# Mixture of experts on one Trainium2 core: three places for split expert weights, waits counted in blocks, one set of table look-ups a block, and hidden rows transposed between the gate/up halves

## The chip, the cores and the metric

The kernel runs on one core of one Trainium2 chip. The metric is the device time of one execution in microseconds; the median of three runs stands for the kernel.

## What is computed

One layer of a diffusion backbone for 512 latent tokens and 256 context tokens of width 1024: modulated RMSNorm, a combined input projection, three mixers (neighbourhood attention, short convolution, gated linear attention), their merge and output projection, and then a mixture of experts, which is where the change is. All in float32. Of the reference the part that matters:

```python
scores = sigmoid(h @ w_router)                   # 512 x 64
# of 8 groups of experts the best 4, of their experts the best 8 per token
gate_w = scores[eidx] / sum * 2.5
for each block (tok, w, e):                       # tokens sorted by expert, padded to blocks
    xb  = h_pad[tok]
    hid = silu(xb @ w_gate[e]) * (xb @ w_up[e])   # 1024 -> 256, twice
    acc[tok] += (hid @ w_down[e]) * w             # 256 -> 1024
shared = (silu(h @ ws_gate) * (h @ ws_up)) @ ws_down
x = x + gt2 * (shared + routed)
out = rmsnorm(x) * g_final
```

There are 64 experts with hidden width 256, each token goes to 8 of them, and the kernel uses blocks of 128 tokens. Which experts get tokens, and how many blocks each has, is known only when the router has run.

## The kernel before

**Precision by splitting.** The kernel splits each operand of the large products in two float32r tiles: ScalarE copies it rounded (`mhi`, `xT_hi`, `hT2_hi`, "hi") and VectorE subtracts that from the original (`mlo`, `xT_lo`, `hT2_lo`, "lo"). A product is then three matmuls (`mm3`, lines 231 to 233): hi by hi, lo by hi, hi by lo.

**The block loop.** The stage runs over blocks b of 128 rows, each belonging to one expert. Each engine has its own loop (`steps`): the first six steps written out, then pairs of steps in a loop on the device, then the ends. In its step m an engine works on several blocks at different points (`block_of` gives the block that lies `back` steps behind):

- GpSimd gathers the rows of block m (L1424) and scatters the results of block m-4 (L1661).
- SP loads expert weights (`load`, issues at L1408 and L1411): the gate/up halves 0 and 1 for block m, each 512 KB of gate and 512 KB of up, and the down weights (1 MB) for block m-1.
- TensorE transposes the rows of block m (`turn_rows`, L1792, 8 transposes), then the hidden rows of block m-2 (`turn_hidden`, L1802, 2), then does the gate and up projections of block m-1 (`gate_up`, 24 matmuls in two halves of 12) and the down projection of block m-2 (`down`, 12).
- ScalarE splits the transposed rows (`rows_hi`, L1701) and hidden rows (`hidden_hi`, L1709), empties half of the result of block m-3 into `ysb` (L1717), splits the two halves of gate/up weights of block m (`hi`, L1684), applies Silu for block m-1 (L1692) and splits the down weights of block m-1.
- VectorE does the same in the same order for the low parts (`rows_lo` L1756, `hidden_lo` L1763, result L1771, `lo` L1741), and multiplies Silu by up (`hidden`, L1749, writes `mhid`).

All order between engines is by semaphores; each engine works through its own list strictly in order.

**Places.** The split weights of an expert take six tiles: three of `mhi` (gate/up half 0, half 1, down) and three of `mlo`. There are two such places. A raw weight lands where its low part will stand (`wraw` and `mlo` are the same memory). A block whose expert is the same as the block's before (a repeat) loads and splits nothing. For a new expert SP waits until the place is free, piece by piece: half 0 until half 0 of gate/up of the last block that used the place is done (`gu0_done`), half 1 until all of gate/up is done (`gu_done`), the down weights until its down projection is done (`dn_done`):

```python
with sp.If(n > 2):
    sp.wait_ge((gu0_done, gu_done, dn_done)[pc], before)
```

**The table.** Expert, place, and the numbers to wait for are computed on the chip into `blktab`, a row per kind and a column per block. `look(eng, row, b, most)` (L1385) reads one entry into a register of an engine. SP reads `T_NEW` at each of its three calls of `load`, and `T_EXPERT`, `T_COUNT` and `T_BEFORE` in each for a new expert. ScalarE and VectorE read `T_NEW` three times a block and `T_FILLS` or `T_COUNT` for each split; TensorE reads `T_COUNT` and `T_PLACE` at the head of `gate_up` and again of `down`.

**Around the loop.** Before it, VectorE copies the eight tiles of the shared expert's down projection from PSUM to `shacc` (L1592), and a block barrier ends that part. After it, a last part loads the scattered rows back (`yb`, L1871, eight loads of 2 MB), sums them by weight on VectorE (L1921) and TensorE, multiplies by `gt2`, adds `x1`, and does the last norm. `x1`, `shacc` and `gt2` stay in SBUF during the loop.

Of the kernel before, what the change touches and what calls it, by code (L numbers as in the profile page):

```python
# [6 lines left out]
P = 128  # L7
D = 1024
# [107 lines left out]
def build(nc, x, c, ctx, c_ctx, w_mod, b_mod, g_norm1, g_norm2, w_in, na_rpb, w_branch_na, conv_w, w_branch_sc,  # L116
# [24 lines left out]
    with es:  # L141
# [1068 lines left out]
        h2_dram = dram("h2_dram", [SEQ, D])  # L1210
        with nc.Block() as block:
# [76 lines left out]
        blktab = at("blktab", [1, 6, P], 4, I32)  # L1288
        T_EXPERT, T_NEW, T_COUNT, T_FILLS, T_BEFORE, T_PLACE = range(6)
# [15 lines left out]
        def pk(name, shape, kb):  # L1305
# [27 lines left out]
        mhi = at("mhi", [P, 6, 2048], 104, R)  # L1333
        mlo = at("mlo", [P, 6, 2048], 152, R)
        wraw = at("wraw", [P, 6, 2048], 152)
# [12 lines left out]
        wland = [sem(f"expert_landed{i}") for i in range(6)]  # L1348
        mhi_done, mlo_done = ([sem(f"ex_{n}{pc}") for pc in range(3)] for n in ("hi", "lo"))
        (gu0_done, idx_done, idx_seen, xT_t, xT_hid, xT_lod,  # L1350
         gu_done, silud, mhidd, hT_t, hT_hid, hT_lod, dn_done, y_a, y_d, slot_done, xg_zero, place_free) = (sem(n) for n in (
             "ex_half_used idx_col idx_seen ex_xT ex_xT_hi ex_xT_lo "
             "ex_gate_up ex_silu ex_hid ex_hidT ex_hidT_hi ex_hidT_lo ex_down y_act y_dve slot_col ex_x_zero ex_place_free".split()))
# [37 lines left out]
        def load(sp, i, u, back, k, pc):  # L1391

            b, par, there = block_of(i, u, back, k)
            if not there:
                return
            new = look(sp, T_NEW, b, 2)
            for place in range(2):
                with sp.If(new == place + 1):
                    e, n, before = (look(sp, row, b, most) for row, most in ((T_EXPERT, NE - 1), (T_COUNT, NE), (T_BEFORE, NBLK)))
                    s = 3 * place + pc  # L1400
                    with sp.If(n > 2):

                        sp.wait_ge((gu0_done, gu_done, dn_done)[pc], before)
                        sp.sem_inc(place_free, 1)
                    if pc < 2:
                        for g, w in enumerate((w_exp_gate, w_exp_up)):
                            src = w[0][DS(e, 1)].rearrange("a (p c) f -> p (a c f)", p=P)[:, 4 * FF * pc:4 * FF * (pc + 1)]
                            sp.dma_start(wraw[:, s, 4 * FF * g:4 * FF * (g + 1)], src).then_inc(wland[s], 16)  # L1408
                    else:
                        src = w_exp_down[0][DS(e, 1)].rearrange("a (p c) n -> p (a c n)", p=P)  # L1410
                        sp.dma_start(wraw[:, s], src).then_inc(wland[s], 16)  # L1411
# [15 lines left out]
        with nc.Block() as block:  # L1427
            @block.sync
            def _(sp):
# [12 lines left out]
                for u in range(2):  # L1442
                    load(sp, 0, u, 0, None, 0)
                    load(sp, 0, u, 0, None, 1)
                    load(sp, 0, u, 1, None, 2)
# [29 lines left out]
            def _(dve):  # L1475
# [74 lines left out]
                dch(dve, dve.tensor_reduce(col(T_COUNT), isbegun[:, :], AX.X, ALU.add))  # L1550
                dve.tensor_scalar(col(T_BEFORE), late8[:, 1:2], 1.0, 0.0, ALU.subtract, ALU.max)
                dve.scalar_tensor_tensor(out=half[:, 1:2], in0=late8[:, 0:1], scalar=1.0, in1=iota[:, 0:1], op0=ALU.subtract, op1=ALU.is_equal)
                dch(dve, dve.tensor_scalar(half[:, 0:1], col(T_COUNT), 0.5, 0.75, ALU.mult, ALU.subtract))
                dch(dve, dve.tensor_scalar(half[:, 0:1], half[:, 0:1], ROUND, ROUND, ALU.add, ALU.subtract))
# [81 lines left out]
        with nc.Block() as block:  # L1636
# [36 lines left out]
            def _(act):  # L1673
                def hi(i, u, back, k, pc):

                    b, par, there = block_of(i, u, back, k)
                    if not there:
                        return
# [51 lines left out]
            def _(dve):  # L1730
                def lo(i, u, back, k, pc):

                    b, par, there = block_of(i, u, back, k)
                    if not there:
                        return
# [270 lines left out]
```

## Time and profile before

| | |
|---|---|
| median of 3 runs | 1917.76 us (1916.39 to 1926.83) |
| profiled execution | 1918.38 us |
| its span on the core | 1916.4 us |
| TensorE busy | 1644.7 us, 86% |
| VectorE busy | 1052.4 us, 55% |
| ScalarE busy | 789.4 us, 41% |
| DMA share of SP's queue | 42.3% |
| expert weight loads | 104 of gate, 104 of up, 52 of down |

### The profile page before, as it was taken

```text
span 1916.4 us, 31851 instructions
## 1 busy us (share of the span) xinstructions
PE 1644.7 (86%) x7656; PEld 1316.0 (69%) x7657; DVE 1052.4 (55%) x1287; ACT 789.4 (41%) x1008; POOL 354.4 (18%) x316
## 2 busy tenths in 40 slices
PE   3898999977889889999768799989988988899844
PEld 1787888844657768888557677777777766777631
DVE  2527852223654342243356666775766777667738
ACT  3315641234533222222121355665655666455600
POOL 1000000000000000000010234543444454434420
PEclk9898999977899989999889899998999999999977
DMA  8221112204232312323321567886777788767737
GB/s 332 83 66 29 35 53 66 88 28 154 80 98 96 110 45 90 108 88 109 143 73 59 169 210 249 296 294 229 254 279 261 269 293 294 258 237 236 246 129 286
DMA packets 118118, 312.56 MB, mean 163 GB/s; under 512 B 39542, under 2 KB 41854, under 8 KB 109344
## 3 DMA queue, kind: packets, MB, share of 16 engines
q1 hardware_dynamic: 97824, 276.28, 42.3%
q0 software_dynamic: 20224, 35.37, 5.3%
q8 instruction: 40, 0.66, 0.1%
q14 instruction: 30, 0.25, 0.0%
HBM read 309.47 MB, written 40.81 MB: 183 GB/s over the span
## 5 line engine op out<-in xcount | busy, mean ns | idle before, releaser
L1741 DVE TENSOR_TENSOR mlo<-wraw,mhi 128x2048 fp32r<-128x2048 f32 x156 | 356.0, 2291 | 154.7 <-ACT mhi L1684 153.7
L1684 ACT ACTIVATE mhi<-wraw 128x2048 fp32r<-128x2048 f32 x156 | 297.0, 1917 | 140.9 <-DMA wraw<-in_w_exp_up_dram 67.0
L226 DVE TENSOR_TENSOR wlo<-raw,whi 128x2048 fp32r<-128x2048 f32 x51 | 116.6, 2291 | 308.7 <-ACT whi L218 308.7
L231 PE MATMUL PS<-mhi,xT_hi 128*128 x544 | 232.2, 427 | 52.3 <-issue 29.6
L218 ACT ACTIVATE whi<-raw 128x2048 fp32r<-128x2048 f32 x51 | 97.5, 1913 | 369.6 <-PE PS L233 367.2
L233 PE MATMUL PS<-mlo,xT_hi 128*128 x544 | 224.6, 413 | 0.0
L232 PE MATMUL PS<-mhi,xT_lo 128*128 x544 | 223.7, 411 | 0.0
L1661 POOL DMA_INDIRECT y_dram<-ysb,slotcur x68 | 115.9, 1705 | 385.0 <-DVE ysb L1771 380.4
L231 PE MATMUL PS<-hT_hi,whi 128*128 128x512 f32 x416 | 164.6, 396 | 14.0 <-PEq L1024 6.1
L231 PEld LDWEIGHTS PS<-mhi,xT_hi 128*128 128x128 f32 x544 | 110.4, 203 | 82.0 <-issue 60.1
L232 PE MATMUL PS<-hT_hi,wlo 128*128 128x512 f32 x416 | 163.8, 394 | 0.0
L233 PE MATMUL PS<-hT_lo,whi 128*128 128x512 f32 x416 | 163.7, 393 | 0.0
L1424 POOL DMA_INDIRECT xg<-h_dram,idxcur x68 | 117.4, 1727 | 58.2 <-POOL idxcur L1421 58.2
L233 PEld LDWEIGHTS PS<-mlo,xT_hi 128*128 128x128 f32 x544 | 109.1, 200 | 25.2
L232 PEld LDWEIGHTS PS<-mhi,xT_lo 128*128 128x128 f32 x544 | 110.1, 202 | 22.3
L231 PE MATMUL PS<-mhi,hT_hi 128*128 x272 | 106.0, 390 | 1.1 <-DVE hT_lo L1763 1.1
L233 PE MATMUL PS<-mlo,hT_hi 128*128 x272 | 106.4, 391 | 0.0
L232 PE MATMUL PS<-mhi,hT_lo 128*128 x272 | 105.8, 389 | 0.0
L231 PEld LDWEIGHTS PS<-hT_hi,whi 128*128 128x128 f32 x416 | 79.5, 191 | 31.9 <-DVE wlo L226 6.5
L1701 ACT ACTIVATE xT_hi<-PS 128x512 fp32r<-128x512 f32 x136 | 73.4, 592 | 67.0 <-PE PS L1792 65.8
L1756 DVE TENSOR_TENSOR xT_lo<-PS,xT_hi 128x512 fp32r<-128x512 f32 x136 | 87.2, 683 | 14.5 <-ACT xT_hi L1701 14.5
L233 PEld LDWEIGHTS PS<-hT_lo,whi 128*128 128x128 f32 x416 | 79.2, 190 | 16.8
(354 smaller groups left out, 2955.9 us busy)
## 6 DMA issues: line engine op xcount, KB each, us to landing
wraw<-in_w_exp_gate_dram SPq DMA_DIRECT2D x104, 512.0 KB, 4.4
wraw<-in_w_exp_up_dram SPq DMA_DIRECT2D x104, 512.0 KB, 5.5
wraw<-in_w_exp_down_dram SPq DMA_DIRECT2D x52, 1024.0 KB, 5.4
raw<-in_w_in_dram SPq DMA_DIRECT2D x36, 1024.0 KB, 5.0
wmr<-in_w_mod_dram SPq DMA_DIRECT2D x32, 512.0 KB, 4.2
yb<-y_dram SPq DMA_DIRECT2D x8, 2048.0 KB, 10.2
wm<-in_w_mod_dram SPq DMA_DIRECT2D x8, 1024.0 KB, 14.8
raw<-in_w_branch_gla_dram SPq DMA_DIRECT2D x4, 1024.0 KB, 4.9
```

Of the source, the lines that this page charges most:

```text
L218: act.activation(whi[:, i % NSPLIT], raw[:, i % NRAW], ACT.Copy).then_inc(hi_done, 1)
L226: dve.tensor_tensor(wlo[:, i % NSPLIT], raw[:, i % NRAW], whi[:, i % NSPLIT].bitcast(F), ALU.subtract)\
L231: pe.matmul(o, ahi, bhi, start=start, stop=False)
L232: pe.matmul(o, alo, bhi, start=False, stop=False)
L233: return pe.matmul(o, ahi, blo, start=False, stop=stop)
L1424: pool.indirect_dma_start(xg[:, par, :], None, h2_dram, bass.IndirectOffsetOnAxis(ap=idxcur[:, par:par + 1], axis=0), bounds_check=SEQ - 1 ...
L1661: pool.indirect_dma_start(y_dram, bass.IndirectOffsetOnAxis(ap=slotcur[:, par:par + 1], axis=0), ysb[:, par, :], None, bounds_check=SEQ * ...
L1684: act.activation(mhi[:, s, :], wraw[:, s], ACT.Copy).then_inc(mhi_done[pc], 1)
L1701: act.activation(xT_hi[:, par, 4 * h:4 * h + 4, :], PS[:, 2 + h, :], ACT.Copy).then_inc(xT_hid, 1)
L1741: dve.tensor_tensor(mlo[:, s, :], wraw[:, s, :], mhi[:, s, :].bitcast(F), ALU.subtract).then_inc(mlo_done[pc], 1)
L1756: dve.tensor_tensor(xT_lo[:, par, 4 * h:4 * h + 4, :], PS[:, 2 + h, :], xT_hi[:, par, 4 * h:4 * h + 4, :].bitcast(F), ALU.subtract).then_i ...
```

## The change

- There are three places (`NPL = 3`) in place of two: `mhi`, `mlo` and `wraw` have nine tiles each. They take the memory of `x1`, `shacc` and `gt2`. So the shared expert's result is multiplied by `gt2` and added to `x1` ahead of the loop, `x1` is stored to DRAM (`x1_dram`), ScalarE waits for that store before the second block's split, and the last part reads `xsh` (the stored `x1`) and `gt2` back.
- SP loads all three pieces of a new expert together in step b, after one wait: `dn_done` up to the first block of the expert two before it (`T_BEFORE` now takes the third latest expert begun). 
- `mhi_done` and `mlo_done` count blocks: for a repeat ScalarE and VectorE increment them without a split, so the others wait for b + 1 and need no `T_COUNT`.
- Each engine looks its entries up once a block: SP `T_NEW`, `T_EXPERT`, `T_BEFORE`; ScalarE `T_NEW`, `T_FILLS`; VectorE `T_NEW`; TensorE `T_SLOT`, at the head of a step.
- The order inside a step: ScalarE and VectorE split half 0 first, then the rows and hidden rows, then half 1, (result), Silu or its product, and the down weights of the same block. TensorE transposes the hidden rows between the two halves of gate/up.
- ScalarE empties both halves of the result; VectorE none.

The three `body` functions below are those of ScalarE, VectorE and TensorE, in this order.

```diff
-        def load(sp, i, u, back, k, pc):
+        def load(sp, i, u, k):
...
-            new = look(sp, T_NEW, b, 2)
-            for place in range(2):
+            new = look(sp, T_NEW, b, NPL)
+            for place in range(NPL):
                 with sp.If(new == place + 1):
-                    e, n, before = (look(sp, row, b, most) for row, most in ((T_EXPERT, NE - 1), (T_COUNT, NE), (T_BEFORE, NBLK)))
-                    s = 3 * place + pc
-                    with sp.If(n > 2):
-                        sp.wait_ge((gu0_done, gu_done, dn_done)[pc], before)
+                    e, before = look(sp, T_EXPERT, b, NE - 1), look(sp, T_BEFORE, b, NBLK)
+                    with sp.If(before > 0):
+                        sp.wait_ge(dn_done, before)
                         sp.sem_inc(place_free, 1)
+                    for pc in range(3):
+                        s = 3 * place + pc
...
-                dve.tensor_scalar(col(T_BEFORE), late8[:, 1:2], 1.0, 0.0, ALU.subtract, ALU.max)
+                dve.tensor_scalar(col(T_BEFORE), late8[:, NPL - 1:NPL], 1.0, 0.0, ALU.subtract, ALU.max)
...
-                    dve.tensor_copy(shacc[:, t, 512 * h:512 * h + 512], PS[:, tile["bank"], :]).then_inc(emptied["D"], 1)
+                    dve.tensor_tensor(shacc[:, t, half_cols], PS[:, tile["bank"], :], gt2[:, half_cols], ALU.mult).then_inc(emptied["D"], 1)
+                    dve.wait_ge(emptied["D"], tile["nth"])
+                    dve.tensor_tensor(x1[:, t, half_cols], x1[:, t, half_cols], shacc[:, t, half_cols], ALU.add).then_inc(x1f, 1)
...
+                def hi(b, new, fills, pc):
+                    for place in range(NPL):
                         with act.If(new == place + 1):
                             s = 3 * place + pc
+                            act.wait_ge(wland[s], fills * (32 if pc < 2 else 16))
                             act.activation(mhi[:, s, :], wraw[:, s], ACT.Copy).then_inc(mhi_done[pc], 1)
+                    with act.If(new == 0):
+                        act.wait_ge(mhi_done[pc], b)
+                        act.sem_inc(mhi_done[pc], 1)
...
                 def body(i, u, k):
+                    b, par, there = block_of(i, u, 0, k)
+                    if there:
+                        new, fills = look(act, T_NEW, b, NPL), look(act, T_FILLS, b, NE)
+                        if isinstance(b, int) and b == 1:
+                            act.wait_ge(x1_out, 16)
+                        hi(b, new, fills, 0)
                     rows_hi(i, u, k)
                     hidden_hi(i, u, k)
+                    if there:
+                        hi(b, new, fills, 1)
                     result(i, u, k)
-                    hi(i, u, 0, k, 0)
-                    hi(i, u, 0, k, 1)
                     silu(i, u, k)
-                    hi(i, u, 1, k, 2)
+                    if there:
+                        hi(b, new, fills, 2)
...
-                def body(i, u, k):
+                def body(i, u, k):
+                    b, par, there = block_of(i, u, 0, k)
+                    if there:
+                        new = look(dve, T_NEW, b, NPL)
+                        lo(b, new, 0)
                     rows_lo(i, u, k)
                     hidden_lo(i, u, k)
-                    result(i, u, k)
-                    lo(i, u, 0, k, 0)
-                    lo(i, u, 0, k, 1)
+                    if there:
+                        lo(b, new, 1)
                     hidden(i, u, k)
-                    lo(i, u, 1, k, 2)
+                    if there:
+                        lo(b, new, 2)
...
                 def body(i, u, k):
+
+                    before = last_slot[0] if u and k is None else slot_of(i, u, 2, k)
+                    slot = last_slot[0] = slot_of(i, u, 1, k)
                     turn_rows(i, u, k)
+                    gate_up(i, u, k, slot, 0)
                     turn_hidden(i, u, k)
-                    gate_up(i, u, k)
-                    down(i, u, k)
+                    gate_up(i, u, k, slot, 1)
+                    down(i, u, k, before)
...
+                        sp.dma_start(gt2[:, :], bass.AP(tensor=rows_dram.tensor, offset=3 * D, ap=[[0, P], [1, D]])).then_inc(gf_in, 16)
+                    if n == 1:
+                        sp.dma_start(xsh[:, :, :], x1_dram.rearrange("(t p) d -> p t d", p=P)).then_inc(xsh_in, 16)
```

## Rows read from the trace of the kernel before

**Rows 1.** Table by stretches: busy us of each engine (count), clock, DMA share, GB/s

```profile
1089.35:1811.98 722.63, 647.87 (x2992) 535.62 (x2991) 502.18 (x475) 425.54 (x476) 308.09 (x256) 0.96 0.76 260
...
1853.10:1916.40 63.30, 28.61 (x48) 11.05 (x48) 53.87 (x52) 4.60 (x8) 11.53 (x16) 0.74 0.76 307
```

**Rows 2.** Table by stretches, ScalarE's line 1701 (`xT_hi`) alone

```profile
1089.30:1812.00 722.70, 70.18 (x130) 0.96 0.76 260
```

**Rows 3.** Timeline of TensorE: start us, length us, line, operation, idle before

```profile
1402.72 1.04 PE L1792 MATMUL PS<-ident,xg 128*128 128x128 f32 x8
...
1412.05 1.04 PE L1792 MATMUL PS<-ident,xg 128*128 128x128 f32 x8
1415.61 0.50 PE L1802 MATMUL PS<-ident,mhid 128*128 128x128 f32 x2 [2.52 <-DVE mhid L1749]
...
1418.03 0.63 PE L232 MATMUL PS<-mhi,xT_lo 128*128 x1
1418.46 0.63 PE L233 MATMUL PS<-mlo,xT_hi 128*128 x1
```

**Rows 4.** Timeline of TensorE: last matmul of one down projection, first and last of another

```profile
1100.04 0.40 PE L233 MATMUL PS<-mlo,hT_hi 128*128 x1
...
1424.69 0.39 PE L231 MATMUL PS<-mhi,hT_hi 128*128 x1
...
1427.18 0.40 PE L233 MATMUL PS<-mlo,hT_hi 128*128 x1
```

**Rows 5.** Timeline of SP's queue: issues of down weight loads

```profile
1540.47 0.34 SPq L1411 DMA_DIRECT2D wraw<-in_w_exp_down_dram  x1
...
1552.91 0.34 SPq L1411 DMA_DIRECT2D wraw<-in_w_exp_down_dram  x1
...
1627.94 0.34 SPq L1411 DMA_DIRECT2D wraw<-in_w_exp_down_dram  x1
```

**Rows 6.** Line 1385 (`look`) on SP, 1537.1 to 1541: min/median/max ns, first, last start

```profile
L1385 SPq TENSOR_LOAD <-blktab x4: 263/264/273, 1537.4 to 1539.6; - x4
```

**Rows 7.** Waits of SP's queue, 1515 to 1646: us in total, times, longest

```profile
SPq L1404 <- PE PS L233: 3.1, 1, 3.1
```

**Rows 8.** Table by stretches, ScalarE's line 1684 (`mhi`) alone

```profile
1200.80:1306.80 106.00, 50.03 (x27) 0.94 0.83 284
1339.00:1371.10 32.10, 15.00 (x9) 0.95 0.72 245
1382.00:1427.40 45.40, 20.53 (x12) 0.96 0.80 278
...
1515.00:1646.20 131.20, 61.02 (x33) 0.95 0.83 282
...
1743.60:1812.00 68.40, 32.37 (x18) 0.95 0.76 259
```

**Rows 9.** Timeline of SP's queue: three issues

```profile
1100.68 0.35 SPq L1411 DMA_DIRECT2D wraw<-in_w_exp_down_dram  x1
...
1416.66 0.35 SPq L1408 DMA_DIRECT2D wraw<-in_w_exp_gate_dram  x1
...
1436.50 0.34 SPq L1408 DMA_DIRECT2D wraw<-in_w_exp_gate_dram  x1
```

**Rows 10.** Timeline of ScalarE: two splits that waited for their loads

```profile
1422.41 1.92 ACT L1684 ACTIVATE mhi<-wraw 128x2048 fp32r<-128x2048 f32 x1 [0.61 <-DMA wraw<-in_w_exp_up_dram]
...
1444.84 1.92 ACT L1684 ACTIVATE mhi<-wraw 128x2048 fp32r<-128x2048 f32 x1 [2.59 <-DMA wraw<-in_w_exp_up_dram]
```

**Rows 11.** Timeline of VectorE: splits of rows, hidden rows and weights

```profile
1419.05 1.28 DVE L1756 TENSOR_TENSOR xT_lo<-PS,xT_hi 128x512 fp32r<-128x512 f32 x2
1420.25 0.41 DVE L1763 TENSOR_TENSOR hT_lo<-PS,hT_hi 128x256 fp32r<-128x256 f32 x1
...
1424.36 2.30 DVE L1741 TENSOR_TENSOR mlo<-wraw,mhi 128x2048 fp32r<-128x2048 f32 x1 [0.23 <-ACT mhi L1684]
```

**Rows 12.** Groups of VectorE's instructions: busy us, mean ns, idle before

```profile
L1592 DVE COPY shacc<-PS 128x512 f32<-128x512 f32 x8 | 5.5, 692 | 4.8 <-PE PS L233 4.8
```

More of the change, by code:

```diff
@@ L1284, in build @@
         tokidx = at("tokidx", [P, NBLK], 202.5, U32)
-        blktab = at("blktab", [1, 6, P], 4, I32)
-        T_EXPERT, T_NEW, T_COUNT, T_FILLS, T_BEFORE, T_PLACE = range(6)
+        blktab = at("blktab", [1, 5, P], 4, I32)
+        T_EXPERT, T_NEW, T_FILLS, T_BEFORE, T_SLOT = range(5)
+        NPL = 3
         blkcol = at("blkcol", [P, 8], 203.5)
@@ L1554, in _ @@
[L1554 to L1558 removed]
+                dch(dve, dve.tensor_reduce(half[:, 0:1], isbegun[:, :], AX.X, ALU.add))
@@ L1617, in _ @@
                 pe.wait_ge(blk_done, 1)
-                for row in range(6):
+                for row in range(5):
                     mm = pe.matmul(PS[0:1, B_CT if row < 4 else B_RK, row % 4 * P:(row % 4 + 1) * P], blkcol[:, row:row + 1], ident[:, :],
@@ L1639, in body @@
                 def body(i, u, k):
[L1640 to L1643 removed]
+                    load(sp, i, u, k)
+                steps(sp, body, 0, first=2)
             @block.gpsimd
@@ L1673, in _ @@
             def _(act):
[L1674 to L1678, printed above, removed]
-                    new = look(act, T_NEW, b, 2)
-                    for place in range(2):
+                def hi(b, new, fills, pc):
+                    for place in range(NPL):
                         with act.If(new == place + 1):
                             s = 3 * place + pc
-                            act.wait_ge(wland[s], look(act, T_FILLS, b, NE) * (32 if pc < 2 else 16))
+                            act.wait_ge(wland[s], fills * (32 if pc < 2 else 16))
                             act.activation(mhi[:, s, :], wraw[:, s], ACT.Copy).then_inc(mhi_done[pc], 1)
+                    with act.If(new == 0):
+                        act.wait_ge(mhi_done[pc], b)
+                        act.sem_inc(mhi_done[pc], 1)
                 def silu(i, u, k):
@@ L1730, in _, with lo @@
             def _(dve):
[L1731 to L1735, printed above, removed]
-                    new = look(dve, T_NEW, b, 2)
-                    for place in range(2):
+                def lo(b, new, pc):
+                    for place in range(NPL):
                         with dve.If(new == place + 1):
                             s = 3 * place + pc
-                            dve.wait_ge(mhi_done[pc], look(dve, T_COUNT, b, NE))
+                            dve.wait_ge(mhi_done[pc], b + 1)
                             dve.tensor_tensor(mlo[:, s, :], wraw[:, s, :], mhi[:, s, :].bitcast(F), ALU.subtract).then_inc(mlo_done[pc], 1)
+                    with dve.If(new == 0):
+                        dve.wait_ge(mlo_done[pc], b)
+                        dve.sem_inc(mlo_done[pc], 1)
                 def hidden(i, u, k):
```

123 lines of the change are left out of this document (63 added, 60 removed).

## Prediction

> **What bounds the kernel now.** I read the 40 slices of the page first: from about 1090 to 1812 us TensorE is busy nine tenths and the DMA engines seven to eight tenths, on every slice, so no share of busy time names the limit. I then cut that stage out with the table by stretches [rows 1]: the block loop of the mixture of experts runs 722.63 us, and [rows 2] count 130 halves of `xT_hi` in it, that is 65 blocks (two halves each), 11.1 us a block.
>
> The timeline of TensorE shows what a block costs when nothing is late [rows 3]: from one set of row transposes (L1792) to the next 9.33 us. 65 x 9.33 = 606 us, so 116 us of the stage are waits. The second interval in the same rows shows one: after the transposes at 1412.05 TensorE sits 2.52 us until `mhid` is there, then reads its table again, and its next matmuls start 0.43 us apart (1418.03, 1418.46) instead of 0.23 (1424.69 to 1427.18, eleven steps [rows 4]). That is the lower of the two clocks, 1.2 in place of 2.4 GHz, after an idle stretch of some 4 us.
>
> Why is `mhid` late? The queue of SP answers it. Where every block brings a new expert, [rows 5] show the issue of successive `w_exp_down` loads at 1540.47, 1552.91 ... 1627.94: seven steps, 12.5 us each. In 131 us of that run SP waited for a semaphore 3.1 us in all [rows 7]. What fills it is the table: each of the three `load` calls of a new expert's block looks up four entries, and [rows 6] show four such TENSOR_LOADs between 1537.4 and 1539.6, a step of (1539.6 - 1537.4) / 3 = 0.7 us, 2.5 to 2.9 us a call. Three calls give 8 us, and the rest of the 12.5 is branches, waits and the five issues. So in runs of new experts SP's look-ups are the bound, not TensorE and not the DMA engines, which are at 0.83 [rows 8].
>
> How much of the stage is such a run? [Rows 8] count `mhi`, three for each new expert, in stretches between row transposes: 27, 9, 12, 33 and 18, that is runs of 9, 3, 4, 11 and 6 blocks that all bring a new expert. The stretch of 9 occurs three times (1339.0, 1470.5 and 1679.6; the first is shown), so there are seven runs with 39 blocks. Elsewhere at least one block in three reuses the expert before it.
>
> **The change, part by part.** *SP* now looks up three entries a new block instead of twelve (`T_NEW`, `T_EXPERT`, `T_BEFORE`), and issues all five loads together. 3 x 0.7 + five issues at about 0.45 = 4.4 us, plus branches, against 12.5. SP stops being the bound; taken alone this is worth up to the 116 us.
>
> *The wait of that load* is what counts against it. Before, half 0 of the gate/up weights of block b waited for `gu0_done` of block b-2 and half 1 for `gu_done`, the middle and near the end of TensorE's step b-1. Now everything waits for `dn_done` to reach the start of the expert two back. If blocks b-2, b-1 and b are three different experts, that start is b-2, so the load waits for the down projection of block b-3, the last thing in TensorE's step b-1 (TensorE does down of block m-2 in its step m). The third place gives no lead there: it is filled at the beginning of step b. If one of the last two experts has a second block, the wait ends a whole step (9.33 us) earlier.
>
> *The order on ScalarE and VectorE* closes this into a loop. In step b, `hi(b, 0)` now stands first on ScalarE, ahead of `rows_hi(b)` and `hidden_hi(b-2)`; `lo(b, 0)` stands first on VectorE, ahead of `rows_lo(b)` and `hidden_lo(b-2)`. They wait for the load of block b. Down of block b-2 waits for `hidden_lo(b-2)`, and the load of block b+1 waits for that down projection. The length of one turn, from rows of before [rows 4, 9 to 11]:
> - end of the down projection (1100.04 + 0.40) to the issue behind its wait (1100.68): 0.24
> - issue of the gate half (1416.66) to the start of `mhi` that waited for its pair (1422.41): 5.75
> - `mhi` to the start of `mlo` (1424.36): 1.95; `mlo`: 2.30
> - two `xT_lo` (1419.05 to 1420.25): 1.20; `hT_lo`: 0.41; hand-over about 0.05
> - together 11.9 us at which down of block b-2 can start. TensorE has finished its rest of the step after 9.33 - 2.9 = 6.4 us, so it sits some 5 us, no less than in [rows 3], where slow matmuls followed. Down takes 2.9 us at the full clock (1424.69 to 1427.58). In [rows 3] eight steps were slow, of which one is shown; eight such steps of 0.2 us more make it 4.5. I take 4.5.
> - one turn: 16.4 us (14.8 at the full clock).
>
> So in a run of n new experts, n - 2 blocks take 16.4 us where they now take about 11.9 (131.2 / 11, [rows 8]). The seven runs give 7 + 1 + 2 + 9 + 1 + 1 + 4 = 25 such blocks. A look by the DMA engines themselves: a block in a run keeps them busy 0.83 x 11.9 = 9.9 us, so 16.4 is not their limit.
>
> The page "DMA: Bandwidth & Descriptors" of the Trainium skill (Anatomy of one DMA) puts a DMA at about 2.0 us plus bytes over 436 GB/s. For the 1 MB of a gate/up pair that would be an estimate of 4.4 us instead of the 5.75 of the trace, a turn of 15.0 and 35 us less in the sum; the trace's own figure is used.
>
> *The other 40 blocks.* Their loads are issued a step or more ahead, SP has time, and what cost TensorE time is removed or moved: `look` of `T_COUNT` and `T_PLACE` ahead of the gate/up matmuls (now ahead of the row transposes, under the down matmuls), and `turn_hidden` now comes after half of gate/up, 12 x 0.23 = 2.7 us later, which covers the 2.52 us stall of [rows 3]. ScalarE has per new block 3 x 1.9 (`mhi`), 1.1, 0.4, 0.4 and now both halves of `ysb`, 1.2: 8.8 us, below 9.33; VectorE 3 x 2.3, 1.2, 0.4, 0.4: 8.9. I put these blocks at 9.33. If that cover is too thin they cost up to 10.8, the mean outside the two long runs now ((722.6 - 106.0 - 131.2) / 45): 40 x 1.5 = 60 us more, taken only in part at the upper end. Waits counted in blocks and the extra `If`s cost TensorE nothing; repeated blocks get an increment in place of a split.
>
> *Before the loop* the eight copies of the shared expert (0.692 us each, [rows 12]) become a multiply and an add of the same width on VectorE, about 1.45 us with the wait between them, against 6 x 0.227 = 1.36 us for the six matmuls of a tile: VectorE ends some 1.5 us later, and the block barrier with it. The first `mlo` ahead of `xT_lo` adds as much: +3. Storing `x1` (2 MB) is issued there and waited for before the second expert; by then the first one's three splits have taken 6 us, so I count 0 and 3 us at the most. *After it*, `gt2` and `xsh` add 2.6 MB ahead of the third part of `yb`. At the 307 GB/s of that stage [rows 1] that is 8.5 us if the DMAs set its pace, and nothing if their idle 0.24 x 63 us takes it. VectorE is busy 53.9 of 63.3 us there, so both are near: +4. That the first of five sums becomes a multiply, and that the table has a row less and some small operations more, I count at nothing.
>
> **Sum.** 25 x 16.4 + 40 x 9.33 = 410 + 373 = 783 us, against 722.6: +60.6; with +3 and +4, +68. The profiled execution took 1918.38 us (span 1916.4), 0.6 above the median of the runs shown. Forecast 1986 us, 3.5% slower. 0.5%, about 10 us, is what a measurement of this kernel can tell from no change.
>
> **Rivals.**
> 1. *The same loop, short.* TensorE keeps its clock in down, and the pair lands as fast as a single 1 MB load (0.35 us less): turn 14.45, 25 x 14.45 + 373 = 734, in all 1937. For it: the eight slow steps are read from one place. Against: TensorE idles no less here than there. Up to 1960 with part of it.
> 2. *The same loop, long.* The pair issued at 1436.50 was used only at 1444.84, 8.3 us later [rows 9, 10], with a gather and a scatter of rows beside it; each block has one of each. Turn 19.0: 848, in all 2051. For a few blocks this will be so, for all of them I doubt it, because at a slower pace they have more room.
> 3. *Faster: the third place does give the lead.* If the loads of a run came early enough, the 25 blocks would go at the pace of the DMA engines, 9.9 us: 248 + 373 = 621, in all 1824. It decides from a turn below (722.6 - 7 - 373) / 25 = 13.7 us on. For it: SP, the present bound, is freed. Against: the chain above has no term that the third place shortens, and its three biggest ones are measured. "Best Practices" of the Trainium skill's page "Trainium Kernel Development and Optimization" asks to double-buffer so that DMA overlaps compute; by that rule a third buffer can only help, which is this case.
> 4. *Gain and loss cancel*, a turn between 13.3 and 14.1: within 10 us of before.
>
> **Chances.** Forecast (1965 to 2020) 0.60; rival 1 0.13; rival 2 0.11; rival 3 0.13; rival 4 0.03. The range 1935 to 2030 takes in the forecast, rival 1 nearly whole and the lower part of rival 2, about 0.8; its own range is 1965 to 2020. Faster 0.13, same 0.03, slower 0.84.
>
> **What would show it.** In the profile after, intervals between row transposes near 9.3 us for blocks with a repeat among the last three, and near 16 us in the runs; in these TensorE idle for about 5 us ahead of down, released by `hT_lo`, with slow matmuls in down; `mhi` of half 0 waiting for its load and `hT_hi` behind it; SP waiting for down instead of reading its table; a lower DMA share in the runs, about 0.6. I am wrong if the first load of a run's block is issued before down of block b-3 ends, or if `hT_lo` of block b-2 runs ahead of `mlo` of block b; and the other blocks fail if they show waits for `mlo` or `mhid` of a microsecond or more.

## The result, and the profile after

The changed kernel takes 2035.85 us (median of 4 executions, 2035.25 to 2036.32) against 1919.21 us for the kernel before on the same chip: a ratio of 1.060 [1.057, 1.063], 6% slower. The forecast was 1986 us with a range to 2030. Its sign and its mechanism came, its size fell short by 50 us, and the time lies above the range.

The table by stretches of the kernel after, for the block loop, one block of a run of new experts, and the last stage (columns as in [rows 1]):

```profile
1093.35:1925.70 832.35, 667.87 (x2992) 545.33 (x2992) 469.22 (x413) 451.73 (x540) 291.66 (x256) 0.89 0.63 224
1635.39:1652.42 17.03, 11.37 (x48) 9.05 (x46) 8.55 (x7) 8.11 (x9) 4.87 (x4) 0.80 0.59 213
1972.00:2034.50 62.50, 30.21 (x48) 11.50 (x48) 46.12 (x44) 4.60 (x8) 7.46 (x12) 0.75 0.79 323
```

The loop grew from 722.63 us [rows 1] to 832.35: 109.7 of the 118 us. TensorE does the same 2992 matmuls, now at a mean clock of 0.89 of full (before 0.96), with the DMA engines at 0.63 (before 0.76): all of them idle more. The loop begins 4.0 us later (1093.35 against 1089.35), and what follows it takes 108.8 us against 104.4. 109.7 + 4.0 + 4.4 = 118.1, and the profiled spans differ by 2034.5 - 1916.4 = 118.1.

Where the 109.7 us lie is read from TensorE's timeline, by the starts of the row transposes (L1800, before L1792). First two blocks of the quiet kind, then the first of the nine blocks that the forecast counted in the long run, and the first one behind that run:

```profile
1102.82 0.38 PE L1800 MATMUL PS<-ident,xg 128*128 128x128 f32 x2
1112.18 1.04 PE L1800 MATMUL PS<-ident,xg 128*128 128x128 f32 x8
...
1582.58 0.60 PE L1800 MATMUL PS<-ident,xg 128*128 128x128 f32 x4
...
1738.17 1.04 PE L1800 MATMUL PS<-ident,xg 128*128 128x128 f32 x8
```

An undisturbed block takes 9.36 us. These nine blocks take (1738.17 - 1582.58) / 9 = 17.3 us each. Over the whole loop the 25 blocks it named take 441.2 us, 17.65 each (before 11.8 at the same places, and 12.5 when each place is taken one block later, where the slow blocks of that kernel lie), the shortest 16.82, and no other block takes more than 12.4; the other 40 take 391.2 us, 9.78 each.

One turn of such a block, in the timelines of SP's queue, ScalarE, VectorE and TensorE (start us, length us, idle before in brackets):

```profile
1290.77 0.33 SPq L1412 DMA_DIRECT2D wraw<-in_w_exp_gate_dram  x1
...
1308.17 0.34 SPq L1412 DMA_DIRECT2D wraw<-in_w_exp_gate_dram  x1
```

```profile
1297.29 1.91 ACT L1686 ACTIVATE mhi<-wraw 128x2048 fp32r<-128x2048 f32 x1 [8.88 <-DMA wraw<-in_w_exp_up_dram]
1299.10 1.07 ACT L1706 ACTIVATE xT_hi<-PS 128x512 fp32r<-128x512 f32 x2
1300.06 0.39 ACT L1714 ACTIVATE hT_hi<-PS 128x256 fp32r<-128x256 f32 x1
```

```profile
1299.23 2.29 DVE L1750 TENSOR_TENSOR mlo<-wraw,mhi 128x2048 fp32r<-128x2048 f32 x1 [8.49 <-ACT mhi L1686]
1301.44 1.28 DVE L1768 TENSOR_TENSOR xT_lo<-PS,xT_hi 128x512 fp32r<-128x512 f32 x2
1302.63 0.41 DVE L1775 TENSOR_TENSOR hT_lo<-PS,hT_hi 128x256 fp32r<-128x256 f32 x1
```

```profile
1290.14 0.39 PE L233 MATMUL PS<-mlo,hT_hi 128*128 x1
...
1303.31 0.79 PE L231 MATMUL PS<-mhi,hT_hi 128*128 x1 [6.13 <-ACT ysb L1723]
1303.90 0.63 PE L232 MATMUL PS<-mhi,hT_lo 128*128 x1
1304.33 0.63 PE L233 MATMUL PS<-mlo,hT_hi 128*128 x1
...
1307.54 0.40 PE L233 MATMUL PS<-mlo,hT_hi 128*128 x1
```

Down ends at 1290.53, the gate half is issued at 1290.77, `mhi` starts at 1297.29, `mlo` at 1299.23, `hT_lo` ends at 1303.04, down starts at 1303.31 after 6.13 us of idle time with steps of 0.43 us, ends at 1307.94, and the next gate half goes out at 1308.17: a closed loop of 17.4 us. (TensorE's idle time is put down to `ysb`, but the copy that ends there is that of block b-3, and down of block b-2 asks only for the one of b-4; what it waited for is `hT_lo`, 0.27 us ahead.) The waits from 1090 to 1940 (us in total, times, longest), first the engines', then SP's own:

```profile
DVE mlo L1750 <- ACT mhi L1686: 288.9, 91, 9.4
ACT mhi L1686 <- DMA wraw<-in_w_exp_up_dram: 223.6, 34, 9.9
```

```profile
SPq L1406 <- PE PS L233: 527.7, 49, 18.1
```

SP waits 528 us for down projections. In the kernel before it was 3.1 us in one run [rows 7] and, from 1090 to 1830,

```profile
SPq L1404 <- PE PS L233: 66.4, 21, 10.2
```

So SP's look-ups are no longer the bound, the wait is.

### The profile page after: what moved, and what is told of

It is laid out like the page before. It is cut to its first block and busy times, and to the rows that moved or that the text cites. A ratio compares the mean times of both kernels' runs of the same rounds, so it can differ in the third digit from the quotient of the medians.

```text
span 2034.5 us, 27949 instructions
## 1 busy us (share of the span) xinstructions
PE 1667.7 (82%) x7654; PEld 1327.3 (65%) x7655; DVE 1015.4 (50%) x1228; ACT 816.6 (40%) x1076; POOL 338.9 (17%) x316
## 5 line engine op out<-in xcount | busy, mean ns | idle before, releaser
L231 PE MATMUL PS<-mhi,hT_hi 128*128 x272 | 130.4, 479 | 154.8 <-ACT ysb L1723 83.1
L233 PE MATMUL PS<-mlo,xT_hi 128*128 x544 | 215.5, 396 | 0.0
L232 PE MATMUL PS<-mhi,xT_lo 128*128 x544 | 213.3, 392 | 0.0
L1667 POOL DMA_INDIRECT y_dram<-ysb,slotcur x68 | 98.5, 1449 | 510.2 <-ACT ysb L1723 501.9
L231 PEld LDWEIGHTS PS<-mhi,hT_hi 128*128 128x128 f32 x272 | 62.8, 231 | 180.7 <-issue 167.2
L232 PE MATMUL PS<-mhi,hT_lo 128*128 x272 | 123.9, 455 | 0.0
L233 PE MATMUL PS<-mlo,hT_hi 128*128 x272 | 122.5, 450 | 0.0
L232 PEld LDWEIGHTS PS<-mhi,xT_lo 128*128 128x128 f32 x544 | 103.7, 191 | 18.3
L1425 POOL COPY idxcur<-tokidx 128x1 uint32 (+1 forms) x68 | 104.5, 1537 | 26.4 <-PE PS L1800 18.2
L1428 POOL DMA_INDIRECT xg<-h_dram,idxcur x68 | 88.5, 1301 | 58.1 <-POOL idxcur L1425 58.1
```

Of the source, the lines that this page charges most:

```text
L231: pe.matmul(o, ahi, bhi, start=start, stop=False)
L232: pe.matmul(o, alo, bhi, start=False, stop=False)
L233: return pe.matmul(o, ahi, blo, start=False, stop=stop)
L1425: pool.tensor_copy(idxcur[:, par:par + 1], tokidx[:, DS(b, 1)]).then_inc(idx_done, 1)
L1428: pool.indirect_dma_start(xg[:, par, :], None, h2_dram, bass.IndirectOffsetOnAxis(ap=idxcur[:, par:par + 1], axis=0), bounds_check=SEQ - 1 ...
L1667: pool.indirect_dma_start(y_dram, bass.IndirectOffsetOnAxis(ap=slotcur[:, par:par + 1], axis=0), ysb[:, par, :], None, bounds_check=SEQ * ...
```

## The experiments

All were timed beside the kernel before. "25" and "40" are the mean us of the 25 forecast blocks and of the others, from starts of row transposes. In e3 and e5, as in the kernel before, the slow blocks come one block later; there each place is taken one block later, and 24 of them lie inside the loop. At the same places as in the other rows e3 has 12.15 and 10.48, e5 10.63 and 10.35.

| run | edit | median us | ratio to before | 25 | 40 |
|---|---|---|---|---|---|
| after | | 2035.9 | 1.060 [1.057, 1.063] | 17.65 | 9.78 |
| e1 | rows ahead of weight splits | 1931.9 | 1.006 [1.003, 1.009] | 12.73 | 10.28 |
| e2 | one wait a piece | 1855.9 | 0.969 [0.963, 0.976] | 10.77 | 9.57 |
| e3 | e1 and e2 | 1927.9 | 1.005 [1.003, 1.007] | 12.33 | 10.43 |
| e4 | half 0 lands first | 2032.1 | 1.061 [1.054, 1.068] | 17.55 | 9.84 |
| e5 | before, 8 look-ups for 12 | 1876.5 | 0.981 [0.974, 0.988] | 11.06 | 10.08 |
| e6 | e2, hidden rows first | 1845.6 | 0.964 [0.959, 0.969] | 10.55 | 9.48 |
| e7 | e2, two places | 2178.4 | 1.135 [1.129, 1.141] | 20.84 | 11.20 |
| e8 | e4 without its extra cost | 2015.5 | 1.051 [1.046, 1.057] | 17.15 | 9.73 |
| e9 | after, 14 matmuls more | 2139.5 | 1.115 [1.111, 1.119] | 17.27 | 12.56 |
| e10 | e7, down load a block later | 2254.6 | 1.178 [1.174, 1.181] | 19.26 | 13.98 |
| e11 | e6, gather ahead of scatter | 1830.5 | 0.955 [0.952, 0.957] | 10.11 | 9.40 |
| e12 | after, 24 matmuls more | 2211.7 | 1.152 [1.149, 1.155] | 16.21 | 14.82 |
| e13 | e10, down split later too | 1862.6 | 0.970 [0.967, 0.974] | 10.68 | 9.84 |
| e14 | e13 with the edits of e6, e11 | 1867.4 | 0.972 [0.969, 0.974] | 10.94 | 9.82 |

**Breaking the loop at either end: e1, e2, e3.** e1, on ScalarE (on VectorE alike with `lo`):

```diff
-                        hi(b, new, fills, 0)
                     rows_hi(i, u, k)
                     hidden_hi(i, u, k)
                     if there:
+                        hi(b, new, fills, 0)
                         hi(b, new, fills, 1)
```

> The changed kernel with the split of half 0 put back behind the rows and hidden rows on ScalarE and VectorE; the wait for down and the three places stay. Theory A (the loop down, load, split, hidden rows, down): the hidden rows no longer wait for a load, so the turn of 17.6 us is gone. The next chain runs over two steps: load to mhi 6.8, three mhi 5.7, result and Silu 1.6, last mlo 2.3, xT_lo and hT_lo 1.6, down 2.9, together 21 us for two blocks, 10.5 to 11 each. 25 x 10.7 + 40 x 9.6 = 652 us for the block loop in place of 832, in all about 1856 us. Theory B (ScalarE has too much work, now that it empties both halves of the result, or TensorE's clock is the cause): the order of the same work changes nothing of that, 2000 us or more.

e2 gives each piece of a load its own wait back, and keeps everything else of the change:

```diff
-                    with sp.If(before > 0):
-                        sp.wait_ge(dn_done, before)
-                        sp.sem_inc(place_free, 1)
                     for pc in range(3):
                         s = 3 * place + pc
+                        with sp.If(before > 0):
+                            sp.wait_ge((gu0_done, gu_done, dn_done)[pc], before)
+                            sp.sem_inc(place_free, 1)
```

> The changed kernel with its order kept, but each piece of a place waits for its own release as before (half 0 for gu0_done, half 1 for gu_done, down weights for dn_done), with three places and one set of look-ups. Theory A: half 0 of block b is then issued at the end of TensorE's step b-2, one step earlier, and stands ready when its split comes first in step b. Run blocks at 10 to 10.5 us, near the 9.9 us that the DMA engines need: 25 x 10.2 + 40 x 9.6 = 639 us, in all about 1843 us. Theory B (ScalarE's work or the clock): 2000 us or more.

> The piecewise waits of e2 and, with them, the order of e1 (row and hidden splits ahead of the weight splits). Theory A: once the loads come early, nothing is left of the loop for the old order to break, and e1's other blocks (10.28 us against 9.78) say that this order costs about half a microsecond a block, because the row transposes then wait for their gather: the 25 blocks at 10.8, the others at 10.0, 670 us in the stage, 1874 us in all, slower than e2's 1856. Rival B: the two repairs add up, since hidden rows no longer wait behind a landing: below 1846 us. Equal to e2 within 8 us would say that the order is worth nothing once the waits are right.

Either edit takes the 25 blocks out of the loop (12.7 and 10.8 us for 17.65), so the loop consists of what the forecast said: the late wait and the order behind it. But they are not equal, and two of the three expectations missed: e1 was to come to 1856 us and took 1932, e3 was to come to 1874 and took 1928 (e2: 1843 and 1856). With e1's order the other 40 blocks get slower, and on top of e2 that order costs 72 us (e3). The largest waits of ScalarE and TensorE in e3, 1090 to 1700, point to where:

```profile
ACT xT_hi L1705 <- PE PS L1800: 107.1, 23, 7.9
ACT hT_hi L1713 <- PE PS L1810: 103.7, 56, 3.7
...
PE PS L1800 <- DMA xg<-h_dram,idxcur: 60.1, 20, 5.5
```

When a gather of rows is late, TensorE waits, ScalarE waits for TensorE, and in this order all weight splits stand behind it; in e2 one of them fills that time, and the last of these waits is 20.7 us there. That is read from the waits and not tested by a run of its own, nor is why the gathers come later in e3. What the runs do show is that "weight split first" is the faster order when loads are early (e2 against e3) and closes the loop when they are late (after against e1).

**The table look-ups: e5.** The kernel before, with the two calls of `load` for block b drawn into one (8 look-ups a new expert for 12); waits and orders unchanged:

```diff
-                    load(sp, i, u, 0, k, 0)
-                    load(sp, i, u, 0, k, 1)
-                    load(sp, i, u, 1, k, 2)
+                    load(sp, i, u, 0, k, (0, 1))
+                    load(sp, i, u, 1, k, (2,))
```

> The kernel before with one thing changed: SP reads its table entries once for both gate/up halves of a block, so 8 in place of 12 look-ups for a new expert. Theory A (in runs of new experts SP's look-ups set the pace of the kernel before): 4 x 0.7 = 2.8 us less of SP's 12.5 us a block, so that something else (DMA engines 9.9, ScalarE and VectorE) stops it near 10.5: 25 blocks x 1.4 = 35 us less, about 1885 us. Rival (SP's pace only follows that of the others): within 5 us of before, 1918.

45 us faster than the kernel before beside it (1921.6 us), the runs at 11.06 us a block for 12.5: the look-ups, with the branches that go with them, were a bound of the kernel before, as read from [rows 5 to 7].

**The landing term: e4, e8.** SP holds back half 1 and the down part until half 0 has landed. e8 (e4 has the `look` inside, behind the wait for down):

```diff
                     e, before = look(sp, T_EXPERT, b, NE - 1), look(sp, T_BEFORE, b, NBLK)
+                    fills = look(sp, T_FILLS, b, NE)
...
+                        if pc == 1:
+                            sp.wait_ge(wland[3 * place], fills * 32)
+                            sp.sem_inc(place_free, 1)
```

> The changed kernel, but SP waits until half 0 of a new expert has landed before it issues half 1 and the down weights (one look-up of T_FILLS more). Theory C (of the 6.5 to 7 us from issue to mhi, about 1.2 come from the expert's own later pieces, which share the DMA engines with half 0): the turn falls from 17.6 to about 16.4 us, 25 x 1.2 = 30 us less, in all 2006 us. Rival D (the gather and scatter of rows beside it make the landing long, or it is simply this long): the turn stays, 2036 us, or is longer by the later pieces.

> The kernel after with half 0 of a load landed before its half 1 and its down part are issued, as in e4, but with the extra look-up taken ahead of the wait for the down projection, where e4 had it behind. Theory: e4 gained 0.74 us a turn on the landing and lost 0.70 on the look-up; without that loss the 25 blocks come to 16.9 us instead of 17.65, about 18 us less, 2017 us. Rival: half 1, issued 6 us later, becomes the next to be late (its split stands between the hidden rows and the results), and the turn stays at 17.5: 2032 us or more.

From issue to `mhi` the 25 turns take 6.51 us in after, 5.77 in e4 and 5.89 in e8. e4, expected at 2006 us, lost it again: one look-up behind the wait moved the issue from 0.23 to 0.93 us after the end of down. e8 keeps 0.5 us a turn and comes to 2015.5 us, as expected. Its SP waits, 1089 to 1930:

```profile
SPq L1412 <- DMA wraw<-in_w_exp_up_dram: 263.8, 49, 9.4
SPq L1407 <- PE PS L233: 218.7, 40, 8.2
```

The time has only moved from one wait to the other. The forecast's 5.75 us was taken where the pair had nothing of its own expert behind it; with 2 MB more in the queues it takes 0.6 to 0.7 longer.

**The clock term: e9, e12.** Matmuls that change nothing, into the bank that down then overwrites:

```diff
-                        pe.wait_ge(hT_lod, b + 1)
                         s = DS(slot + 2, 1)
+                        for _ in range(14):
+                            pe.matmul(PS[:, 4 + 2 * par, :], xT_hi[:, 1 - par, 0], mhi[:, s, 0:512], start=True, stop=True)
+                        pe.wait_ge(hT_lod, b + 1)
```

> The kernel after with 14 more matmuls of 128x512 ahead of every down projection, into the bank that the down projection then overwrites, issued before the wait for the hidden rows (they leave the result as it is). They keep TensorE busy while it would sit idle in the 25 blocks. Theory: down costs 4.87 us in these turns only because TensorE comes to it from idle and its clock has fallen; with the stall filled it takes about 3 us, and the turn comes from 17.65 to 16 us although there is more work; the other 40 blocks, with 14 x 0.227 = 3.2 us more, go to 12.9 us. 25 x 16 + 40 x 12.9 = 916, about 2120 us in all. Rival: the slow steps come from something else than the idle time, the down projection stays at 4.9 us and the turn at 17.6 us or more: 2160 us.

> As e9, with 24 matmuls in place of 14 ahead of each down projection. In e9 TensorE still sat 2 to 4.5 us ahead of down, and in the one turn where it sat only 2.3 us down ran at the full clock and took 2.86 us, the turn 15.5. Theory: with 24 x 0.227 = 5.4 us of matmuls the rest of the idle time goes in nearly every one of the 25 blocks, the clock stays up and down takes 2.9 us: turn 15.7 us, though TensorE does more. The other 40 blocks go to 9.37 + 5.4 = 14.8 us. 25 x 15.7 + 40 x 14.8 = 985, about 2190 us. Rival: the clock falls in these stretches for another reason, or the down matmuls stay slow at a busy engine: turn 17.3 us as in e9, or above: 2225 us.

In e9 some idle time is left ahead of down, 2.79 us in the mean for 6.12 in after. The first down matmul of two neighbouring blocks, and the table by stretches for these blocks:

```profile
1789.46 0.50 PE L231 MATMUL PS<-mhi,hT_hi 128*128 x1 [2.31 <-DVE hT_lo L1775]
1806.72 0.80 PE L231 MATMUL PS<-mhi,hT_hi 128*128 x1 [4.42 <-DVE hT_lo L1775]
```

```profile
1776.86:1792.32 15.46, 13.15 (x61) 10.78 (x60) 6.94 (x7) 8.04 (x9) 2.91 (x4) 0.98 0.66 237
1792.32:1811.85 19.53, 15.11 (x61) 12.10 (x60) 10.85 (x8) 8.19 (x10) 7.30 (x6) 0.83 0.57 196
```

After 2.31 us of idle time it is 2.86 us from the first down matmul to the next block's transposes, at a clock of 0.98; after 4.42 us it is 5.13, at 0.83. The first of the two is the only one of e9's 25 turns that kept the full clock. The other 24 had 2.13 to 4.42 us of idle time and took 4.2 to 5.3 us, so the pair shows the two levels and not how much idle time it takes. In e12 the idle time is gone or at most 1.56 us in 23 of the 25 turns, and down runs at the full clock in all of these; in the two others it is 2.76 and 3.25 us, and down is slow. Two of the 23 read

```profile
1810.61:1827.57 16.96, 15.25 (x72) 12.12 (x70) 8.86 (x8) 8.01 (x9) 5.27 (x6) 1.00 0.61 207
1827.57:1842.67 15.10, 15.10 (x70) 12.42 (x71) 8.24 (x8) 8.12 (x9) 4.43 (x4) 1.00 0.67 246
```

Down, from its first start to its last end, falls to 3.15 us in the mean of the 25 (after 4.87, e9 4.64) and the turn to 16.21, with 24 matmuls more in it. The whole kernels are slower all the same, 2139.5 and 2211.7 us for an expected 2120 and 2190, as the other 40 blocks do the added matmuls too. What is left over 14.8, the forecast's turn at the full clock, is mostly the landing, 6.93 us here for 5.75. So the slow steps are TensorE at 1.2 in place of 2.4 GHz after its idle time, and they cost 1.7 us a turn.

**The order on TensorE and GpSimd: e6, e11.**

```diff
-                    gate_up(i, u, k, slot, 0)
                     turn_hidden(i, u, k)
+                    gate_up(i, u, k, slot, 0)
```

> e2 with the hidden rows' transposes put back ahead of the first half of the gate/up matmuls (the order of before on TensorE). Theory A (the prediction's cover): in before TensorE sat up to 2.52 us until the hidden rows were there, and the 2.7 us of matmuls between cover that. If half of the 65 blocks have such a stall it comes back with 1 to 2.5 us: 30 to 80 us, 1890 to 1930 us. Rival B: with the loads early the hidden rows are ready anyway, and the order on TensorE is worth nothing: 1856 us within 8.

e6 is no slower than e2 but some 10 us faster (the two intervals overlap), against an expected 1890 to 1930 us: the cover that the forecast saw in the new order isn't needed when loads are early. ScalarE's wait for the hidden rows, 93.9 us in e2, is no longer among the dozen largest; its wait for the gate and up product (`msg`) has grown instead, from 14.2 to 98.4 us. In its long run the table by stretches shows the DMA engines at 0.93 and the clock at 0.98:

```profile
1492.15:1586.21 94.06, 87.73 (x415) 71.17 (x414) 78.09 (x64) 73.49 (x81) 53.15 (x37) 0.98 0.93 338
```

e11 lets a block's scatter follow the next gather:

```diff
                 def scatter(i, u, k):
-                    b, par, there = block_of(i, u, 4, k)
+                    b, par, there = block_of(i, u, 5, k)
```

> e6 with one queue changed: on GpSimd the scatter of a block's results stands behind the next block's gather of rows instead of ahead of it (the scatter of block b-5 follows the gather of block b). In e6 the row transposes still wait for their gather in some of the blocks (13 us in the stage), and GpSimd waits 240 us for results with the next gather behind it. Theory: the gathers are issued up to 6 us earlier, these waits go: 1845 to about 1830 us. Rival: the gather then competes with the weight loads at the same time, or the DMA engines (0.93 busy in the long run of e6) are the limit, and nothing changes: 1845 within 6.

1830.5 us, as expected. TensorE's waits for a gather ahead of its row transposes, 13.2 us in e6 from 1090 to 1700, are gone here, and TensorE is busy nearly all of the loop:

```profile
1090.00:1718.00 628.00, 615.19 (x2994) 511.58 (x2993) 464.00 (x411) 447.58 (x538) 303.29 (x256) 1.00 0.83 299
```

**What the third place is worth: e7, e10, e13, e14.** e7 is e2 with `NPL = 2` and the tiles moved up by 24 KB:

```diff
-        NPL = 3
+        NPL = 2
```

> e2 with two places for split weights instead of three; waits, orders and look-ups as in e2. Theory A: with three places a load may start a block earlier than with two, and this is what the third place gives once each piece waits only for its own use: without it the 25 blocks go from 10.8 to about 11.5 to 12.5 (before has 12.5 with two places and SP as its bound, e5 11.06), the others stay at 9.6 to 10: 1875 to 1905 us. Rival B: the DMA engines (0.89 busy in e2's runs) are the limit, two places are enough and the third gives nothing: 1856 us within 8.

> e7 with the order of loads that before has: gate and up of block b, then down of block b-1 (five look-ups for a new expert more or less in two calls, 6 in all), two places, and the hidden rows as in e7. In e7 the turn of the 25 blocks was 20.8 us: SP stood at the down part's wait, with the next expert's gate behind it. Theory A: it is not the number of places but the down load's wait standing ahead of the next gate load that closed e7's loop, and the third place only makes the grouped load possible: with the late down load two places do nearly as well as three, the 25 blocks at 11 to 11.5 us, 1865 to 1880 us. Rival B: the third place itself gives the lead: these blocks stay above 13 us, and the time above 1920 us.

> e10 with the split of the down weights one block later as well, on ScalarE and VectorE, as before has it. In e10 these queues waited for down weights of block b (13.5 us at most) that SP issues only after the gates of block b+1, so e10 closed a loop of its own. Theory A: with the late load and the late split together two places keep up: the 25 blocks at 11 to 11.7 us (e5, which has this order, 11.06), 1860 to 1885 us, and the third place is worth what it allows, the grouped load, not a lead. Rival B: it stays above 13 us a block and 1920 us, so the third place is itself what gave e2 its time.

> e13 with the two changes that took e2 to e11: the hidden rows' transposes ahead of gate/up, and each scatter behind the next gather on GpSimd. Theory: the third place gives no lead of its own (e13, two places, 1862.6; e2, three places, 1855.9), so the same two changes bring two places to the same time as three: 1830 to 1842 us, the 25 blocks at 10.1 to 10.4 us. Rival: with the other waits gone the third place begins to count, and two places stay at 1850 us or more.

e7 and e10 did not do what I had expected, and their waits (1090 to 1700, e10) say why:

```profile
ACT mhi L1687 <- DMA wraw<-in_w_exp_down_dram: 267.9, 25, 13.5
```

In e7 SP holds the down load of block b until down of b-2 ends, with the next gates behind it (gate issue 3.57 us after down, for 0.23). e10 issued that load a block later, but ScalarE still asked for it at the old place:

```diff
+                    b, par, there = block_of(i, u, 1, k)
                     if there:
-                        hi(b, new, fills, 2)
+                        hi(b, look(act, T_NEW, b, NPL), look(act, T_FILLS, b, NE), 2)
```

With this edit (e13, VectorE alike) two places give 1862.6 us, within 7 us of e2's three. At the fastest setting it is otherwise: e14 stays at 1867.4, e11 is 37 us faster. Of the 25, the first one counted in each of the seven runs (the run's third block) takes 12.4 us in the mean in e14 and 9.35 in e11, 21 of the 37 us. For one of them, TensorE's timeline in e14 and then in e11:

```profile
1504.29 1.04 PE L1803 MATMUL PS<-ident,xg 128*128 128x128 f32 x8
1514.16 0.79 PE L231 MATMUL PS<-mhi,hT_hi 128*128 x1 [3.12 <-DVE hT_lo L1777]
1518.60 0.61 PE L1803 MATMUL PS<-ident,xg 128*128 128x128 f32 x4
```

```profile
1488.06 1.04 PE L1799 MATMUL PS<-ident,xg 128*128 128x128 f32 x8
1497.38 0.89 PE L1799 MATMUL PS<-ident,xg 128*128 128x128 f32 x6
```

14.3 us against 9.3. So with three places there is a load in hand at the start of a run. How much of the 37 us is the place itself isn't separated: e14 also takes a new block's entries in two calls on SP, and loads and splits the down weights one block later. Over the long run itself the DMA engines are at 0.91 (e14) and 0.96 (e11), so neither can go much faster there. The rival of e14's expectation was right, its theory was not. Why e14 is no faster than e13 stays open.

## Why the prediction was right in kind and short in size

**Right.** The loop over SP's wait, `hi(b, 0)`, `lo(b, 0)`, the hidden rows and down exists link by link, in exactly the 25 blocks named; e1 and e2 each open it. SP's look-ups were the bound before (e5). The slow steps of down go when the idle time is filled (e12). What follows the loop came at +4.4 us for +4. That the loop begins 4.0 us later for +3 says little: in the profiles of the ten kernels with three places, whose program ahead of the loop is alike, it begins between 1086.5 and 1095.1 us, 1089.9 in the mean, and in before and e5 at 1089.4 and 1083.9. In the last stage VectorE now waits 7.8 us for `yb` ahead of its sums (before 2.2) and 0.9 for `xsh`. Rivals 1 and 4 needed a turn of 14.45 us or less, which none of the 25 has.

**The step that was mis-sized: the turn, 16.4 us, measured 17.65.** 25 x 1.25 = 31 us of the 50. By terms, foretold and measured:

- end of down to issue 0.24, 0.23
- issue to `mhi` 5.75, 6.51. The price came from a pair with nothing behind it in the queues; e4 and e8 measure the rest of the expert's own load at 0.6 to 0.7 us. Rival 2 had this direction but, at 8.3 us, too much of it.
- `mhi` to `mlo` 1.95, 1.94; `mlo` to the end of `hT_lo` 3.91, 3.82
- hand-over 0.05, 0.26. In after, TensorE's sequencer has two instructions between its wait for `hT_lo` and the first down weights, a semaphore event at 1303.09 and the arithmetic for the address `s` at 1303.19. The edit of e9 and e12 computes `s` ahead of the wait; there the two are gone from this place and the hand-over is 0.05 to 0.06, though in e9 TensorE still sits 2.79 us. So it is work on the chain that the forecast left out, not a price of the idle engine.
- down 4.5, 4.87. The forecast took the eight slow steps of the one place of [rows 3]. Here the 25 blocks have 6 to 11 slow steps of 0.43 us, 8.7 in the mean, and the first of them takes 0.59 us.

In us of the 25 blocks that is 19 for the landing, 9 for down and 5 for the hand-over, less 2 for the splits. The measured time lies nearer to rival 2 (2051 us) than to the forecast, but not by rival 2's step, which had 8.3 us for the landing alone.

The page "DMA: Bandwidth & Descriptors" of the Trainium skill (Anatomy of one DMA) gave an estimate of 4.4 us for the landing. The page gives that fit for DMAs issued by GpSimd, and these are issued by SP. The trace has more, 5.89 us from issue to use even where nothing of its own expert follows the pair (e8).

**The second miss: the other 40 blocks, 9.33 us, measured 9.78.** 40 x 0.45 = 18 us. An undisturbed one takes 9.37; six of 10.7 to 12.3 us make 12 of the 16 us above that, and five of the six end in a wait of TensorE for its next gather of rows, 1.1 to 2.8 us, 9.6 us together. The two longest, in TensorE's timeline:

```profile
1515.14 1.97 PE L1800 MATMUL PS<-ident,xg 128*128 128x128 f32 x8 [2.39 <-DMA xg<-h_dram,idxcur]
...
1826.84 0.37 PE L1800 MATMUL PS<-ident,xg 128*128 128x128 f32 x1 [2.80 <-DMA xg<-h_dram,idxcur]
```

The sixth is the block behind 1515.14, which waits for nothing there but begins with transposes that take 1.97 us for 1.04. So the step that failed here is that the forecast put no wait on these blocks: it named 10.8 as what they cost with thin cover and added none of it, and the wait it feared was for `mlo` or `mhid`, not for the gather. On GpSimd each gather stands behind the scatter of an earlier block. These blocks come down to 9.48 us in e6 and, with the gather ahead of the scatter, to 9.40 in e11, with the same work on TensorE.

**Rival 3, the third place gives the lead (1824 us),** was wrong for this change; e11 comes near its time, 1830.5, with 10.11 us for the 25 blocks. What stood against it was neither the number of places nor SP's look-ups but, in this order of the splits, one wait put behind down for all three pieces. "Best Practices" of the Trainium skill's page "Trainium Kernel Development and Optimization" asks to double-buffer so that DMA overlaps compute. The kernel with the third buffer is the fastest here (e11, 37 us ahead of e14), but only where a load may start when its own piece is free; with this order and one wait for all pieces 6% are lost.

## What to carry to other kernels

A buffer gives lead only from the moment its release lets the load start: follow the release back to the engine that signals it, and then each queue in order from the landing to that engine again. If the chain closes, price it as a loop, with the landing measured beside the same traffic, and with TensorE at its lower clock if it idles in the loop. When a load is moved in one queue, move what waits for it in every other queue by as much (e10 against e13).

## What the runs showed that I had not expected

- A kernel with more matmuls in its turn had the shorter turn: 17.65 us in after, 16.21 with 24 matmuls more (e12). The total was longer all the same. In e9 one turn kept the full clock after 2.31 us of idle time, while another had slow steps after 2.13: the idle time alone does not tell which.
- One look-up on SP behind a wait costs 0.70 us on the chain (e4), as its step of 0.7 in [rows 6] says, though none of it counts as busy time. The semaphore event and the address arithmetic behind TensorE's wait cost 0.21 us each turn (0.26 us of hand-over in after, 0.05 in e9).
- The order of one scatter and one gather on GpSimd is worth 15 us (e6 to e11), with GpSimd busy less than half the time.
